# Attention scores in two passes over the query tiles, with the feed-forward part of the last 512 tokens placed between the scores of the second pass

## What was changed

- Pairs 0 and 1 run all 16 tiles as before. Pairs 2 to 7 then run tiles 12 to 15 alone; these first 56 units hold 80,256 of the 141,312 keys of all units. All projections, the convolution, the layer norm, the gates and the output product are dealt out over these 56 units and the three after them.
- The q, k and v of pairs 2 to 7 are stored to DRAM (tiles 0 to 11 of q, the keys up to there). A second pass runs tiles 11 to 8 of pairs 7 to 2, and then tiles 7 to 0 of pairs 2 to 7, 72 units with 61,056 keys; ten of its twelve visits load q, k and v again.
- Between the units of the second pass the plan deals out the mixing, w_o, norms, feed-forward in and out of the last 512 tokens. The tail has three groups of tokens left. w_ffn_out is cast to bf16 in DRAM once.
- `aw` now lies over `om`: three buffers in all for both. ScalarE's sigmoid of a unit waits for the transposes of the unit three before; VectorE's subtraction waits for them no more.
- Three slots of q, k, v in place of two; two sets of projection weights in place of one; other addresses for nearly every buffer.

```diff
+FR = 2
+def make_visits():
+    visits = []
     for p in range(NP):
-        units += [(p, i) for i in (range(16) if p % 2 == 0 else range(15, -1, -1))]
+        tiles = range(16) if p < FR else range(12, 16)
+        visits.append((p, p % 3, list(tiles) if p % 2 == 0 else list(tiles)[::-1], None))
+    held = {(NP - 1) % 3: NP - 1, (NP - 2) % 3: NP - 2}
+    last = None
+    for group, pairs in (((11, 10, 9, 8), range(NP - 1, FR - 1, -1)), (range(7, -1, -1), range(FR, NP))):
+        for p in pairs:
+            loaded = None
+            slot = next((s for s in (0, 1) if held[s] == p), None)
+            if slot is None:
+                slot = 1 - last
+                loaded = 128 * (max(group) + 1)
+                held[slot] = p
+            visits.append((p, slot, list(group), loaded))
+            last = slot
+    return visits
...
+def ffn_script():
+    s = [el for f in range(KC) for el in pieces_of(("mx", 0, f))]
+    s += [("GAP",)] * 2
+    so = lambda t: pieces_of(("so", t, 0)) + pieces_of(("so", t, 1))
+    tp = lambda t: pieces_of(("tp", 0, t))
+    s += so(0) + so(1) + [("GAP",)] * 2 + so(2) + [("GAP",)] * 2 + tp(0) + so(3) + [("GAP",)] * 2 + tp(1)
+    s += [("GAP",)] * 3 + tp(2) + [("GAP",)] * 2 + tp(3) + [("GAP",)]
+    for hc in range(FC):
+        s += pieces_of(("dg", 0, hc)) + pieces_of(("du", 0, hc))
+    for a in (0, 2):
+        for h in range(2):
+            s += pieces_of(("d2", a, h)) + pieces_of(("d2", a + 1, h))
+    return s
...
-    first, last = 13, NU - 11
+    first, last = 13, NA + 3
...
-    for s, fs in zip(range(NU - 7, NU - 2), ((0, 1), (2, 3), (4, 5), (6,), (7,))):
-        assert not fill[s]
-        for f in fs:
-            fill[s] += pieces_of(("mx", 0, f))
+    slots = list(range(NA + 5, NU - 8))
+    deal(ffn_script(), slots, [weight[u] for u in slots])
...
-    for g in range(4):
+    for g in range(1, 4):
         nxt = norm_pieces(g + 1) if g < 3 else []
         for s in range(FC // 2):
             plan.append(("D1", g, s, 0))
-            if g == 0:
-                plan.append(("wfo", s, 0, 0))
...
+                elif it[0] == "KL":
+                    n = it[1]
+                    p, slot, tiles, nq = VISITS[n]
+                    before = max(m for m in range(n) if VISITS[m][1] == slot)
+                    u = START[before] + len(VISITS[before][2]) - 1
+                    e.wait_ge(z_done, chunks_through(u))
+                    e.wait_ge(av_done, (u + 1) // 2)
+                    for i in range(3):
+                        e.wait_ge(st_kv[i], kvq_stores(i, NP))
+                    e.dma_start(out=kp[slot][:, 0:nq + NM], in_=kst_d[p][:, 0:nq + NM]).then_inc(ld_kv[slot], 16)
+                    e.dma_start(out=qp[slot][:, 0:nq], in_=qst_d[p][:, 0:nq]).then_inc(ld_kv[slot], 16)
...
-                    if c == 0 and u >= 3:
-                        e.wait_ge(mu_done, 2 * u - 4)
-                    e.activation(out=om[s][:, :, b + off:b + off + w], in_=ppv(n % 2)[:, :, 0:w], func=AF.Sigmoid,
+                    if c == 0 and u >= NS:
+                        e.wait_ge(tr[s], 32 * (u // NS))
+                    e.activation(out=om_of(u)[:, :, off:off + w], in_=ppv(n % 2)[:, :, 0:w], func=AF.Sigmoid,
                                  scale=-0.125).then_inc(om_done, 1)
...
-                    if h == 0 and u >= 3:
-                        e.wait_ge(tr[u % 3], 32 * (u // 3))
                     e.wait_ge(sc_done, 2 * u + h + 1)
-                    e.tensor_tensor(out=aw[u % 3][:, h, b:E], in0=om[u % 3][:, h, b + 1:E + 1], in1=om[u % 3][:, h, b:E],
+                    e.tensor_tensor(out=aw_of(u)[:, h, PAD:PAD + n], in0=om_of(u)[:, h, 1:n + 1], in1=om_of(u)[:, h, 0:n],
                                     op=ALU.subtract).then_inc(mu_done, 1)
```

More of the change, by code:

```diff
@@ L27 @@
 GO = [3, 2, 1, 0]
+NS = 3
+PAD = 112
 def tile_rows(t):
@@ L200, in flushc, with put, force @@
         plan.append(("TS", job))
+    def put(item):
+        plan.append(item)
+        kind, tt = item[0], item[1]
+        follow = {"Q1": ("V1", 900), "V1": ("Q2", 700), "Q2": ("V2", 900), "Q3": ("V3", 900)}.get(kind)
+        if kind == "V1":
+            plan.append(("HS", tt))
+        if kind == "V2":
+            plan.append(("HX", tt + 2) if tt < 2 else ("HR", tt - 2))
+        if kind == "V3":
+            plan.append(("OS", tt))
+            if tt < 2:
+                follow = ("HR", 700)
+                tt += 2
+        if follow:
+            later.append(((follow[0], tt), work[0] + follow[1]))
+    def force(item):
+        while item not in plan:
+            put(later.pop(0)[0])
     def flush6():
         job = pend6.pop(0)
+        if job[0] == "so" and job[1] >= 2 and job[2] == 0:
+            force(("V1", job[1] - 2))
+        if job[0] == "d2" and job[1] >= 2 and job[2] == 0:
+            force(("V3", job[1] - 2))
         if job[0] in ("gg", "gla"):
@@ L241, in scanned @@
             flushc()
+        while later and work[0] >= later[0][1]:
+            put(later.pop(0)[0])
     def flush_stores():
@@ L267, in emit @@
         if el[0] == "LS":
+            if any(x[0] == "LO" for x in stores):
+                flush_stores()
             while any(x[0] == ("lb", el[1]) for x in pend5):
@@ L276, in emit @@
                     flush6()
-            if job[0] == "mx":
-                while pend5:
+            if job[0] == "so":
+                while any(x[0][0] == "mx" for x in pend5):
                     flush5()
-                use = [5]
-            elif job[0] == "lb":
+            if job[0] == "tp":
+                force(("V2", job[2]))
+            if job[0] == "dg":
+                while any(x[0] == "tp" for x in pend6):
+                    flush6()
+                while any(x[0][0] == "du" and x[0][2] <= job[2] - 5 for x in pend5):
+                    flush5()
+            if job[0] == "d2":
+                while any(x[0][0] == "du" for x in pend5):
+                    flush5()
+            if job[0] == "lb":
                 while pend5:
@@ L383, in make_plan @@
     cur = None
-    for s in range(first, NU):
-        lim += rate * weight[s] if s < last else 0.0
+    for s in range(first, last):
+        lim += rate * weight[s]
         plim = max(plim, proj_lim.get(s, plim))
-        urgent = s % 16 == 15 or s >= last - 1
+        urgent = s + 1 in START[:NP]
         while script or proj:
             if cur is None:
-                behind = proj and pcum + 0.4 < plim
-                if not behind and (not script or (cum >= lim and not urgent)):
+                behind = bool(proj) and pcum + 0.4 < plim
+                if cum >= lim and not (urgent and behind) and s < last - 1:
                     break
[L393 to L396, removed]
+                if not behind and not script:
+                    if s < last - 1:
+                        break
+                    behind = True
                 cur = proj if behind else script
@@ L423, in make_plan @@
             scanned(u - 1)
-        while pendc and u > NU - 11:
+        while pendc and u > NA + 2:
             flushc()
+        if u == NA + 4:
+            plan.append(("YL",))
+        if NA <= u < NA + NS:
+            plan.append(("ZP", u))
         while pend6:
@@ L447, in make_plan @@
         if u >= 4 and u % 2 == 0:
-            flush_for(("pv",), UNITS[u - 4][0])
+            if u - 4 < NA:
+                flush_for(("pv",), UNITS[u - 4][0])
             plan.append(("AV", u // 2 - 2))
             yv.append(u // 2 - 2)
+            plan.extend(("KL", n) for n in range(NP, len(VISITS)) if VISITS[n][3] and START[n - 1] + 2 == u)
     while pend5:
@@ L471 @@
 for _k in range(24):
-    CASTS.setdefault(18 + 4 * _k, []).append(_k)
+    CASTS.setdefault(18 + (NA - 16) * _k // 24, []).append(_k)
+for _k in range(FC // 2):
+    CASTS.setdefault(NA + 3 + _k, []).append(24 + _k)
 def norm_pieces(g):
@@ L582, in build_program @@
[L582 to L586, removed]
+    MQ = sb("MQ", [128, 144], BF16, 256)
+    onesb = sb("onesb", [128, 128], BF16, 544)
+    id64 = sb("id64", [128, 64], BF16, 800)
@@ new lines, in build_program @@
+    awf = [sb("aw%d" % i, [128, 2 * (PAD + 4144)], BF16, OM + 17024 * i) for i in range(NS)]
+    aw = [t[:, :].rearrange("p (h n) -> p h n", h=2) for t in awf]
+    om = [a[:, :, :].bitcast(F32)[:, :, PAD // 2:] for a in aw]
+    awc = [t[:, 0:2 * (PAD + 3120)].rearrange("p (h n) -> p h n", h=2) for t in awf]
+    omc = [a[:, :, :].bitcast(F32)[:, :, PAD // 2:] for a in awc]
+    AT = OM + 17024 * NS
+    aT = [sb("aT%d" % i, [128, 17, 2, 256], BF16, AT + 17408 * i) for i in range(2)]
+    KQ = AT + 34816
@@ new lines, in build_program @@
+    qp = [sb("qp%d" % i, [128, SEQ], BF16, KQ + 12608 * i) for i in range(3)]
+    kp = [sb("kp%d" % i, [128, 2080], BF16, KQ + 4096 + 12608 * i) for i in range(3)]
+    vp = [sb("vp%d" % i, [128, 17, 128], BF16, KQ + 8256 + 12608 * i) for i in range(3)]
+    WQ = KQ + 37824
```

(113 more changed lines are left out.)

489 lines of the change are left out of this document (341 added, 148 removed).

## What the kernel has to compute

```python
# per sequence: 16 meta tokens + 2048 tokens, D = 1024, 16 heads of 64, D_FF = 2816
u = rms_norm(h, pre_mix_g); p = u @ w_in            # conv inputs | q | k | v | gates
y_conv = conformer_conv(p_glu, ...)                 # 31-tap depthwise, layer norm, silu, @ w_conv_out
z = q @ k.T / 8                                     # per head, keys s < t only
sp = where(mask, softplus(z), 0); r = reverse_cumsum(sp)
a = exp(where(mask, z - r, -inf)); y_attn = (a @ v) @ w_attn_out
mix = (g_conv * y_conv + g_attn * y_attn) @ w_o
h = h + rms_norm(mix, post_mix_g)
u = rms_norm(h, pre_ffn_g); a, b = split(u @ w_ffn_in)
h = h + rms_norm((silu(a) * b) @ w_ffn_out, post_ffn_g)
```

## Where the time went without the edit

| what | value |
|---|---|
| profiled execution, span of the slowest core | 1920.6 us (the page); timed median 1925.66 us |
| all: PE, VectorE, ScalarE busy | 1527.0, 1247.3, 741.2 us |
| 0 to 700 us: PE, VectorE busy; granted clock | 557.6, 601.3 us; 0.84 to 0.95 |
| 700 to 1200 us: PE, VectorE busy; granted clock | 333.4, 393.5 us; 0.76, 0.85, 0.88 |
| 1200 to 1920 us: PE, VectorE busy | 635.7, 252.5 us |
| share of the DMA engines in the stretches to 1200 us | 0.72 to 1.05 |
| scans and subtractions on VectorE, all | 618.2 and 321.3 us |

### One profiled run, no edit

One profiled execution on the slowest core, in us unless ns is written; L12 is line 12 of the kernel. 1 busy time (PEld: TensorE's weight loads), 2 busy tenths in 40 slices (PEclk: granted clock), 3 DMA queues, 4 the chain that ended last, 5 costly groups with the idle time before them and its releaser, 6 DMA issues.

```text
span 1920.6 us, 29242 instructions; the slowest of 8 cores (1897.3 to 1920.6 us)
## 1 busy us (share of the span) xinstructions
PE 1527.0 (80%) x10472; PEld 711.3 (37%) x10472; DVE 1247.3 (65%) x913; ACT 741.2 (39%) x1189; POOL 257.5 (13%) x351
## 2 busy tenths in 40 slices
PE   3578996998987874476398686569899989989998
PEld 2334442443453432133234233223334434434443
DVE  3899996899997875778689699946322232232222
ACT  4644443444443467876554344102211121121110
POOL 3211000001001042533300100001110010010000
PEclk9789997999998997678699788777789999999999
DMA  7598989868959897958996968896775342352231
GB/s 164 102 131 102 148 128 133 113 108 113 165 103 141 154 151 131 179 115 151 159 167 141 149 158 188 205 280 201 205 210 142 143 175 97 137 183 99 99 110 44
DMA packets 483262, 279.51 MB, mean 146 GB/s; under 512 B 408736, under 2 KB 445728, under 8 KB 474672
## 3 DMA queue, kind: packets, MB, share of 16 engines
q1 hardware_dynamic: 347872, 192.15, 45.1%
q0 software_dynamic: 99024, 55.06, 21.6%
q10 hardware_dynamic: 36224, 30.42, 6.1%
HBM read 194.20 MB, written 55.57 MB: 130 GB/s over the span
## 4 chain that ended last, share of the span: by engine, by line
PE 53%; DMA 13%; DVE 12%; issue 10%; ACT 5%; SPq 4%; POOL 2%; ACTq 1%; DVEq 0%; POOLq 0%
PE pp L1570 13%; PE pp L1634 8%; PE pp L1617 8%; PE pp L1621 7%; DVE om L1285 5%; PE pp L1509 5%; DVE aw L1294 4%; SPq L871 3%; PE pp L1593 3%; PE pp L1445 3%; DMA aT<-aw 3%; DMA ycs<-ycs_d 2%; DMA h<-x 2%; PE pp L1465 2%; PE pp L1494 2%
## 5 line engine op out<-in xcount | busy, mean ns | idle before, releaser
L1285 DVE TENSOR_TENSOR_SCAN om<-om,ones 128x144 f32<-128x144 f32 (+15 forms) x256 | 618.2, 2445 | 67.9 <-ACT om L1080 67.5
L1080 ACT ACTIVATE om<-pp 128x832 f32<-128x832 f32 (+12 forms) x352 | 294.2, 840 | 465.6 <-PE pp L1445 253.8
L1294 DVE TENSOR_TENSOR aw<-om 128x144 bf16<-128x144 f32 (+15 forms) x256 | 321.3, 1296 | 25.1 <-DMA aT<-aw 25.1
L1396 DVE TENSOR_TENSOR hT<-pp,sl 128x512 bf16<-128x512 f32 x88 | 60.2, 690 | 247.8 <-PE pp L1621 231.2
L1617 PE MATMUL pp<-u2T,wsl 128*128 128x512 bf16 x704 | 180.7, 403 | 28.7 <-DVE hT L1396 24.6
L1621 PE MATMUL pp<-u2T,wsl 128*128 128x512 bf16 x704 | 174.6, 393 | 0.0
L1570 PE MATMUL pp<-uT,wq 128*128 128x512 bf16 (+1 forms) x576 | 139.8, 383 | 41.8 <-ACT uT L1089 14.4
L1249 ACT ACTIVATE sl<-pp 128x512 f32<-128x512 f32 x88 | 52.5, 597 | 278.7 <-PE pp L1617 275.9
L1634 PE MATMUL pp<-wfo,hT 128*128 128x512 bf16 x704 | 152.6, 379 | 4.2 <-DVE hT L1396 4.2
L1465 PE MATMUL pp<-aT,vp 128*64 128x256 bf16 (+1 forms) x1280 | 90.7, 295 | 76.6 <-DMA aT<-aw 76.3
L1570 PE MATMUL pp<-uT,wsl 128*128 128x512 bf16 (+1 forms) x640 | 134.4, 352 | 13.9 <-ACT ys L1146 5.4
(11 more groups left out here) (109 smaller groups left out, 1694.3 us busy)
## 6 DMA issues: line engine op xcount, KB each, us to landing
wsl<-wffin_bf SPq DMA_DIRECT2D x44, 1024.0 KB, 5.7
gtL<-gt_d SPq DMA_DIRECT2D x32, 512.0 KB, 5.3
wsl<-wo_bf SPq DMA_DIRECT2D x12, 1024.0 KB, 6.2
wffin_bf<-w_ffn_in POOLq DMA_DIRECT2D x22, 512.0 KB, 16.9
xt<-x SPq DMA_DIRECT2D x16, 512.0 KB, 4.9
y_d<-ys ACTq DMA_DIRECT2D x32, 256.0 KB, 4.9
yg<-y_d POOLq DMA_DIRECT2D x16, 512.0 KB, 5.1
gt_d<-sgt ACTq DMA_DIRECT2D x32, 256.0 KB, 3.9
```

What stands on the lines that cost most here:

```text
L1080: e.activation(out=om[s][:, :, b + off:b + off + w], in_=ppv(n % 2)[:, :, 0:w], func=AF.Sigmoid, scale=-0.125).then_inc(om_done, 1)
L1285: e.tensor_tensor_scan(out=keys, data0=keys, data1=ones1[:, 0:1].to_broadcast([128, n]), initial=1.0, op0=ALU.mult, op1=ALU.mult).then_inc ...
L1294: e.tensor_tensor(out=aw[u % 3][:, h, b:E], in0=om[u % 3][:, h, b + 1:E + 1], in1=om[u % 3][:, h, b:E], op=ALU.subtract).then_inc(mu_done, 1)
L1396: e.tensor_tensor(out=hT[:, hc, :], in0=bank(2 * fi + 1)[:, :], in1=sl[fi][:], op=ALU.mult).then_inc(f_dve, 1)
```

## On the chip

Slower: a run takes 15.3% more time than it did.

The changed kernel takes 1.153 times the time of the one before (95% interval 1.1485 to 1.1579): 2262.0 us median of six runs, 2214.5 us at best, against 1925.0 us. The profiled execution has a span of 2225.8 us, 305.2 us more than before. It lies far outside the predicted 1870 to 2010 us, on the side that was forecast.

A forecast was written before the change was run, and what follows sets the result against it. TensorE was to bound the first stage (890 us), VectorE the second (500 us), with 15 us for loads and waits: 1405 us against 1240, 165 more, less 143 from the tail, about 20 us slower: 1943 us, range 1870 to 2010.

The forecast's parts named there:

- the side that was forecast: Whole kernel: slower by over 0.2%, chance 0.57; about 20 us slower was expected.
- a faster outcome: Attention part: TensorE at 95% and a higher clock, then VectorE at 97%, 1340 us; 1883 us in all; faster chance 0.37.
- The shorter tail: Tail: one of four groups is taken out, which gives back about 143 us.
- The first pass at 90% occupancy: First 56 units: TensorE bounds them with about 800 us of work, which at 90% occupancy takes about 890 us.
- The clock: First pass: a busier TensorE may regain part of the clocks of 0.76 and 0.85, perhaps 40 us.
- The second pass: Second stage of attention: VectorE bounds it, with 410 and 52 us of work, at 93% about 500 us.
- The wait of the sigmoid for transposes: Second stage, short tiles: this wait and loading q, k, v for ten visits add 15 us together.

## Review

### Why the prediction was wrong

The forecast was 1943 us, slightly slower, in a range of 1870 to 2010, from four steps: a tail shorter by 143 us, a first pass (until all work other than attention and feed-forward is done) bound by TensorE at 90% occupancy (890 us), a second pass bound by VectorE (515 us), and a higher clock for a busier TensorE. The span came to 2225.8 us. (The forecast adds its 22 us to the span of 1920.6 us; the 1883 us that it names for a faster outcome starts from the timed 1925.7 us, a slip of 5 us that decides nothing.)

**The main cause of the outcome is packing.** The change deals all convolution, layer norm, gate and projection work over 84.5 thousand keys in place of 133 thousand, and that work still needs 1212 us (1188 before). The keys that it no longer covers, run afterwards, take 430 us more than the 74 us of before; the tail returns 148. So the change lost 454 us ahead of the tail. In the kernel before, with the convolution, layer norm, gates and output product dealt over 82.5 thousand keys (and one kind of store put out earlier, which was not run alone), the same two parts took 259 us more and the kernel was 12.3% slower. That is more than half of the 454 us. The other direction agrees: with four head pairs in place of two running all their tiles first, so over 105 thousand keys, the changed kernel took 2079.4 us, 8.0% slower and not 15.3%.

**The shorter tail: right.** One group less was put at 143 us. The tail took 510 us against 658, so 148 us, and the second products of two groups still start 142.7 us apart.

**The first pass at 90% occupancy: this step failed.** TensorE's work there was well sized, about 800 us forecast and 823 us measured to 1212 us. But its occupancy was 68%, not 90%. The kernel before already showed the better figure: TensorE was busy 887 of the 1188 us of the same work, 75%, and in 700 to 900 us only 111 of 200. I took that idle time to be VectorE's doing, and expected it to go away with fewer scans. It doesn't: with the other work packed tighter in the kernel before, the layer norm stage had 71 us less of VectorE's work in it and went only from 240 to 230 us. Nor was VectorE the limit: with 87 us less of its work in the changed kernel's first pass (subtractions in bf16) that pass took 1184 us in place of 1212. TensorE's idle time there, 389 us, is spread over small waits, most of them inside the other work itself: 59.5 us for the convolution's output read back by DMA, 49.5 us for ScalarE's step of the layer norm statistics, and many shorter ones. The scans had filled these gaps for little, 2 to 3 ns per key in place of about 7.6. Moving the scans out emptied the gaps and moved little forward. At the 75% of the kernel before, the same sum gives 800/0.75, about 1070 us, for the first pass and a kernel near 2120 us. That is still 105 us short of the span, as the occupancy did not stay at 75% but fell to 68% (70% in the packed kernel before).

**The clock: wrong in sign.** I expected up to 40 us back from a TensorE running above the 0.76 and 0.85 of two stretches. The first part got 0.86 against 0.88 before, and the second pass 0.75. TensorE was busy for a smaller share of the time, not a larger one: 68% in the first part against 75%, and 58% in the second pass. The clock isn't the main cause either, as TensorE's busy time rose by only 36 us.

**The second pass: right in time, wrong in what bounds it.** 515 us were forecast for 61 thousand keys with the feed-forward part, bound by VectorE at 93%; the last 57 thousand of them took 504 us. VectorE was busy for 84% of that. With `om` in bf16 in a place of its own and the same waits VectorE had 58 us less to do in this part, and the part took 497 us, only 7 us less. So VectorE doesn't set its length, and that the times agree is in part luck. What sets it was not isolated. The feed-forward part of the last 512 tokens did fit between the scores.

**The wait of the sigmoid for transposes: named, but put too low.** It was put at 15 us together with the loads of q, k and v. The wait alone made the kernel before 0.7% slower, some 14 us, and in the changed kernel with separate buffers of bf16 it cost about 38 us, 22 in the first pass and 16 in the second. The 212 us of it in the trace were the most misleading number there: in the kernel before with this wait, 175 us of it were recorded for 14 us of time.

**What stays open.** Until the other work is done, the changed kernel takes 147 us more than the packed kernel before (1212 against 1065) with as many keys. It also holds projections that the other does later, 85 us of TensorE's time, and the sigmoid's wait, 22 us. The rest, by this estimate some 40 us, was not isolated, nor was the share of the stores of q, k and v in it. From there to the last scan it takes 48 us more (504 against 456), with the feed-forward part of 512 tokens in it. In the second pass TensorE waited 36.2 us for q, k and v to be loaded again; what these loads cost was not run alone. Which single link sets the pace of the packed stretch wasn't isolated either; the idle time lies before many lines, with the sums of the output product (143 us) and of the layer norm (97 us) the largest on VectorE beside the scans.

### What to carry to other kernels

When one bound stage is taken apart to balance two engines, size the stage that remains by the occupancy its own work shows in the profile (75% here), not by the best that the engine reaches elsewhere (over 90% in the tail). Even that was too high here: it fell to 68% when the other engine's work was taken out. Filler work is nearly free only while there are gaps to fill: in the kernel before a key cost 2 to 3 ns under the other work and 7.6 ns alone, so every key pulled out from under it was a loss of about 5 ns. And a wait that a trace records for an engine with idle time is no cost until a run without it says so.

### What the runs showed of the hardware

A subtraction on VectorE with both inputs in bf16 took 721 ns in place of 1297 ns, mean of 256 of the same sizes, although its two inputs are the same row shifted by one element. The scan did not change with the type: 2445 ns in bf16 and 2446 ns in float32. The Trainium skill, "VectorE: DVE Perf Modes", section "The perf-mode tier table", has the two-input operation at twice the rate in bf16 and at the plain rate in float32; the subtractions here came out 1.8 times as fast. The same page, "Mode 2×_1P", asks for operands aligned to 4 bytes; one of the two inputs here begins 2 bytes after the other, and the operation was fast all the same, so on that point the measurement decides.
